# Attention scores: the query's low part against the key's high half alone, on 64 rows per component

### What is the reference?

```python
def differential_attention(q, k, v, lam, sub_g, lam_init):
    ...
    qs = q * jnp.asarray(ATT_QK_DIM ** -0.5, q.dtype)      # 4 heads, 2 components, 64 wide
    ...
    def block(q_blk):
        sc = jnp.einsum('bqhcd,bkhcd->bhcqk', q_blk, k, preferred_element_type=jnp.float32)
        p = jax.nn.softmax(sc, axis=-1)
        w = p[:, :, 0] - lam * p[:, :, 1]
        return jnp.einsum('bhqk,bkhe->bqhe', w.astype(v.dtype), v)
```

### Which lines change?

The low query pieces (c, half) are written only for c == half: two instead of four per 512 queries, each onto the rows of its own component. The four high matmuls of a unit stand first, component 0 then 1, each on 128 rows. Behind them come four low matmuls on 64 rows each, key blocks outside and components inside, adding to the same banks; the two components' finish signals come with the last key block. The product of low query and low key is no longer computed. The wait ahead of the high matmuls is now for the high query pieces, and the wait for the low ones stands ahead of the low matmuls.

```diff
--- before.py
+++ after.py
@@ -564,11 +564,10 @@
 
                 def q_lo(a, pieces):
                     h, i = (4 * a) // nt, (4 * a) % nt
-                    for c_, half in pieces:
-                        pool.wait_ge(qhi_done, 4 * (t0 + a) + Q_PIECES.index((c_, half)) + 1)
+                    for c_ in [c_ for c_, half in pieces if c_ == half]:
+                        pool.wait_ge(qhi_done, 4 * (t0 + a) + Q_PIECES.index((c_, c_)) + 1)
                         rows = slice(64 * c_, 64 * c_ + 64)
-                        pool.tensor_tensor(qhl[64 * half:64 * half + 64, a % 2, 2 + c_, :],
-                                           qT[rows, h, i * P:i * P + BLK],
+                        pool.tensor_tensor(qhl[rows, a % 2, 2 + c_, :], qT[rows, h, i * P:i * P + BLK],
                                            qhl[rows, a % 2, c_, :].bitcast(F32), ALU.subtract).then_inc(qlo_done, 1)
 
                 q_lo(0, Q_PIECES)
@@ -1898,19 +1897,26 @@
                     U = 4 * t0 + u
                     if u < 4 * nt:
                         h, i = u // nt, u % nt
+                        sl = qhl[:, (u // 4) % 2, :, (u % 4) * P:(u % 4 + 1) * P]
                         for c_ in range(2):
                             if i == 0:
                                 pe.wait_ge(klo_done, 2 * (HEADS * s + h) + c_ + 1)
                             if u % 4 == 0:
-                                pe.wait_ge(qlo_done, 4 * (t0 + u // 4) + 2 * c_ + 2)
+                                pe.wait_ge(qhi_done, 4 * (t0 + u // 4) + 2 * c_ + 2)
                             if u:
                                 pe.wait_ge(exp_done, 2 * (U - 1) + c_ + 1)
                             for q in range(L // BLK):
-                                kk = khl[:, h % 2, c_, q * BLK:(q + 1) * BLK]
-                                sl = qhl[:, (u // 4) % 2, :, (u % 4) * P:(u % 4 + 1) * P]
-                                mm(pb[2 * c_ + q], sl[:, c_, :], kk, start=True, stop=False)
-                                last = mm(pb[2 * c_ + q], sl[:, 2 + c_, :], kk, start=False, stop=True)
-                            last.then_inc(sc_done, 1)
+                                mm(pb[2 * c_ + q], sl[:, c_, :], khl[:, h % 2, c_, q * BLK:(q + 1) * BLK],
+                                   start=True, stop=False)
+                        if u % 4 == 0:
+                            pe.wait_ge(qlo_done, 2 * (t0 + u // 4) + 2)
+                        for q in range(L // BLK):
+                            for c_ in range(2):
+                                rows = slice(64 * c_, 64 * c_ + 64)
+                                last = mm(pb[2 * c_ + q], sl[rows, 2 + c_, :],
+                                          khl[rows, h % 2, c_, q * BLK:(q + 1) * BLK], start=False, stop=True)
+                                if q == L // BLK - 1:
+                                    last.then_inc(sc_done, 1)
                     if 2 <= u <= 4 * nt + 1:
                         w, W = u - 2, U - 2
                         pe.wait_ge(wg_done, W + 1)
```

### What did one profiled run look like?

How to read it: one execution, slowest core, us unless ns; L and a number is a source line. 1 busy time by engine, 2 the same in 40 slices (tenths; PEclk the granted TensorE clock), 3 DMA queues, 4 the chain that set the end, 5 groups by cost and what they waited for, 6 DMA issues and landing times.

```text
span 2088.3 us, 31729 instructions
## 1 busy us (share of the span) xinstructions
PE 1911.9 (92%) x11632; PEld 1693.0 (81%) x11632; DVE 1486.4 (71%) x2220; ACT 1072.5 (51%) x1533; POOL 545.0 (26%) x395
## 2 busy tenths in 40 slices
PE   5998997898889989878885999999999999999994
PEld 5887875787669988656675899999999999999994
DVE  3123795997776654989666777777777788787785
ACT  3233335887572333248533556655555556555564
POOL 2434345330771123353511011111101101111111
PEclk9999998999999989989896899999999999999997
DMA  5223221000013332120133677777777777777886
GB/s 194 82 85 127 101 81 61 1 1 1 16 64 134 142 115 98 61 81 1 38 115 152 212 263 257 252 250 240 244 238 250 258 250 251 263 242 269 285 280 224
DMA packets 60898, 327.68 MB, mean 157 GB/s; under 512 B 6608, under 2 KB 12880, under 8 KB 30224
## 3 DMA queue, kind: packets, MB, share of 16 engines
q1 hardware_dynamic: 44496, 267.06, 36.0%
q0 software_dynamic: 16320, 59.52, 9.7%
HBM read 291.16 MB, written 35.39 MB: 156 GB/s over the span
## 4 chain that ended last, share of the span: by engine, by line
PE 75%; DVE 15%; issue 3%; ACT 2%; DMA 2%; POOL 1%; DVEq 0%; ACTq 0%; POOLq 0%
PE psum L2192 18%; PE psum L1818 10%; PE psum L1819 10%; PE psum L1820 10%; PE psum L2193 8%; PE psum L2215 2%; PE psum L2214 2%; PE psum L1930 2%; PE psum L1911 1%; DVE ostat L1378 1%; PE psum L2046 1%; PE psum L1920 1%; PE psum L1912 1%; DVE topi L1197 1%; DVE affT L1198 1%
## 5 line engine op out<-in xcount | busy, mean ns | idle before, releaser
L2192 PE MATMUL psum<-xT,whi 128*128 128x384 f32 x1024 | 296.2, 361 | 1.2 <-DVE xT L1793 1.2
L2192 PE MATMUL psum<-xT,whi_x 128*128 128x384 f32 x1024 | 293.7, 359 | 0.0
L1818 PE MATMUL psum<-ht_hi,whi 128*128 128x512 f32 (+1 forms) x648 | 257.7, 398 | 20.8 <-DVE ht_lo L1189 12.5
L1727 DVE TENSOR_TENSOR wlo_x<-wraw_x,whi_x 128x2048 fp32r<-128x2048 f32 x96 | 218.5, 2288 | 57.6 <-ACT whi_x L1109 57.6
L2193 PE MATMUL psum<-xT,wlo 128*128 128x192 f32 x1024 | 257.6, 252 | 0.0
L2193 PE MATMUL psum<-xT,wlo_x 128*128 128x192 f32 x1024 | 256.4, 250 | 0.0
L540 POOL TENSOR_TENSOR wlo<-wraw,whi 128x2048 fp32r<-128x2048 f32 x39 | 184.6, 4733 | 252.4 <-ACT whi L761 252.4
L1819 PE MATMUL psum<-ht_lo,whi 128*128 128x512 f32 (+1 forms) x648 | 245.9, 379 | 0.0
L1820 PE MATMUL psum<-ht_hi,wlo 128*128 128x512 f32 (+1 forms) x648 | 245.9, 379 | 0.0
L1727 DVE TENSOR_TENSOR wlo<-wraw,whi 128x2048 fp32r<-128x2048 f32 x94 | 213.7, 2286 | 17.0 <-ACT whi L1109 17.0
L2193 PEld LDWEIGHTS psum<-xT,wlo 128*128 128x128 f32 x1024 | 197.2, 193 | 0.6
(11 more groups left out here) (365 smaller groups left out, 4454.3 us busy)
## 6 DMA issues: line engine op xcount, KB each, us to landing
wraw<-moe_chunks SPq DMA_DIRECT2D x96, 1024.0 KB, 5.0
wraw_x<-moe_chunks SPq DMA_DIRECT2D x96, 1024.0 KB
wraw<-w_in_chunks SPq DMA_DIRECT2D x39, 1024.0 KB, 4.9
wraw<-w_out_chunks SPq DMA_DIRECT2D x8, 1024.0 KB, 6.2
xin<-x POOLq DMA_DIRECT2D x12, 512.0 KB, 5.2
acc_scratch<-x POOLq DMA_DIRECT2D x12, 512.0 KB, 2.9
h_scratch<-h POOLq DMA_DIRECT2D x12, 512.0 KB, 3.7
fin<-acc_scratch SPq DMA_DIRECT2D x11, 512.0 KB, 9.6
```

Of the source, the lines that this page charges most:

```text
L1727: tt(moe_lo[i % 4], moe_raw[i % 4].rearrange("p (k n) -> p k n", k=KT), moe_hi[i % 4].bitcast(F32), ALU.subtract).then_inc(w_lo_done, 1)
L1818: mm(out, wh, xh, start=first, stop=False, **kw)
L2192: mm(bank[:, 0:2 * TOK], hi[:, k, cols], xT[:, k, :], start=(k == 0), stop=False)
```

### What were the times without the change?

| | |
|---|---|
| median of 3 runs | 2090.96 us (2089.66 to 2092.32) |
| the profiled execution's own time | 2090.12 us |
| its span in the trace | 2088.3 us |
| PE busy over the span | 1911.9 us (92%) |
| DVE busy | 1486.4 us (71%) |
| ACT busy | 1072.5 us (51%) |
| POOL busy | 545.0 us (26%) |
| attention loop, sample | scores from 341.4 us on, last product with v ends near 512 us |
| attention loop, prompt | first low query piece 923.3 us, last scores 984 us |

### Faster or slower?

New time over old: 1.0074, so slower.

The changed kernel takes 2106.28 us (median of four runs, 2103.54 to 2109.05) beside 2091.11 us for the kernel before (now the median of four runs, 2089.66 to 2092.32): ratio 1.0074, 95% interval 1.0061 to 1.0086. It is slower by 15.2 us. The profiled execution took 2108.85 us, 2.6 us above its median.

A forecast was written before the change was run, and what follows sets the result against it. The prediction took the attention loop to be paced by TensorE and the round trip between engines at nearly the same level. Losses of +7 and +1 us and two gains of about 2 gave about +4: 2095 us, range 2087 to 2104.

The forecast's parts named there:

- the loop: Attention loop: maximum 0 waits for exponential 1 of the unit before, closing a loop of about 4.8 to 5.0 us.
- the two starts: Starts of the sample's and prompt's loops: gain about 2 us, since scores no longer wait for four low pieces.
- settled units of the sample: Sample's attention loop: 24 settled units lose about 0.3 us each, +7 us.
- its first eight: First units of the sample's attention loop: a loss of +1 us.
- the prompt's units: Prompt's attention loop: 16 units gain about 2 us from GpSimd getting out of VectorE's way.
- all other stages: Rest of the kernel: the prediction's sum held no term for it.
- the size of the loop: Sample's attention loop: about 4.8 to 5.0 us a unit, where the average was 4.76.
- the change of rows: TensorE, before component 0's last low matmul ends: an allowance of 0 to 0.15 us.
- The low matmuls do run side by side: TensorE's low halves, on different rows and banks: each pair runs together; if not, loop 5.2 us, end about 2103.
- TensorE's own work: Attention loop: falls by about two matmul steps of 0.23 us, from 4.5 to about 4.05 us a unit.

### Why the prediction missed

Words used here: a unit is one pass of the attention loop (one head, 128 queries). Its scores have two components, 0 and 1; each gets high and low matmuls, then a maximum on VectorE, then an exponential on ScalarE. "Full rows" are low matmuls on all 128 rows, with zeros in the 64 rows that aren't needed. The old order runs component 0's high and low matmuls, then component 1's; the new order runs both high parts, then both low parts. A free unit is one that no other work on ScalarE, VectorE or GpSimd disturbs.

**The main cause: the new order puts more of a unit's work behind the wait for exponential 1 of the unit before, and that lengthens the loop of maximum, exponential and scores.** With full rows and two low pieces, the old order takes 2076.9 us and the new one 2099.5, +22.7 us; a free unit of the sample grows from 4.53 to 5.11 us. Moving only that wait ahead of component 0's low matmuls, with every matmul in its old place, costs 15.3 us (2092.2) and makes the unit 5.0 us, though there the transposes, not the maximum, are what the next exponential waits for last. In the profiled executions the new order adds 17.3 us to the sample's units and the moved wait 13.4; the two starts lose 4.0 by the order and nothing by the moved wait. From the kernel before to the changed one the medians go in four steps: grouping the matmuls by high and low within a component, with the wait for the high pieces, -2.7 us; two low pieces in place of four, -11.3; the new order, +22.7; 64 rows in place of 128 for the low matmuls, +6.7 (sum 15.4, with the kernel before measured again in each set). The changed kernel took 2106.3 us, 15.2 above the kernel before, because the last two are larger than what halving the low pieces gave.

**Named rightly: the loop.** The prediction said that maximum 0 would wait for exponential 1 of the unit before and that the loop would no longer be TensorE's. In the changed kernel a free unit takes 5.04 to 5.13 us, and the exponentials wait for the maximum 19 times between 385 and 500 us, where before it was 4 times.

**The sum, term by term.** In us; measured in the profiled executions, whose spans differ by 18.7 where the medians differ by 15.2:

| term | forecast | measured |
|---|---|---|
| settled units of the sample | +7 | +11.0 |
| its first eight | +1 | +1.7 |
| the two starts | -2 | +2.6 |
| the prompt's units | -2 | -2.2 |
| all other stages | none | +5.6 |

**The first step that failed: the size of the loop.** It was put at 4.8 to 5.0 us and a settled unit's loss at 0.3 us. Measured, the settled intervals average 5.19 instead of 4.71, a loss of 0.48. From component 1's first high matmul to the start of component 0's last low one, 0.71 us for three matmul steps and 0 to 0.15 for the change of rows had been taken; in the unit from 428.48 to 433.57 us it was 1.00. Each of the three steps took 0.32 to 0.34 us instead of 0.24: the one behind the wait for exponential 1, which takes 0.33 with full rows too, the one at the change of rows, and the one behind the change. With the last matmul and the hand-over it was 1.43 us to maximum 0. Among the units that other engines disturb, one of eight rose from 4.57 to 5.64 us, more than a free one. In it VectorE's small multiply ahead of the weighting took 1.81 us instead of 0.22, beside a low key piece on GpSimd, which the change leaves as it is:

```profile
412.80 2.36 POOL L561 TENSOR_TENSOR khl<-kT,khl 64x1024 fp32r<-64x1024 f32 x1 [0.47 <-ACT khl L868]
...
413.37 1.81 DVE L1346 SCALAR_TENSOR_TENSOR ostat<-ostat,rsum,lamt 128x1 f32<-128x1 f32 x1
```

**The second step that failed, with the wrong sign: the starts.** They were to gain 2 us, since four low pieces no longer stand ahead. They lost: from ScalarE's first high piece to the first exponential, 9.7 us instead of 8.1 in the sample and 7.0 instead of 6.0 in the prompt. With the same low matmuls on 64 rows in the old order it is 7.6 and 5.3, so the order made the loss. Component 0 used to be scored, reduced and exponentiated while component 1's operands were still being made; in the new order its low part stands behind component 1's high part there too, and in the sample that waited for VectorE's low keys of component 1:

```profile
343.63 1.22 PE L1909 MATMUL psum<-khl,qhl 128*128 128x512 f32 x2 [0.89 <-DVE khl L1370]
```

**The low matmuls do run side by side, and it saves little here.** Four of them on 64 rows took 0.73 us from first start to last end, four on 128 rows 1.09. That part held. But TensorE's own work was to fall from 4.5 to 4.05 us a unit, and its busy time, averaged over eight units, was 4.67 a unit before and 4.79 in the changed kernel; beside the new order with full rows (4.86) the pairs save 0.08 and not 0.45. The two pairs start 0.34 us apart, where matmuls on full rows follow each other every 0.23. And each change between 128 and 64 rows costs 0.1 to 0.2 us, counted over the step at the change and the one behind it: from the first of two high matmuls behind a wait to the first low one it is 0.66 us against 0.57 with full rows, and from two pairs of low ones to the transposes 0.67 against the 0.46 that two steps take. The Trainium skill, "TensorEngine Tiling (Array Packing)", section "Tiling Modes", says that changing the tiling mode drains TensorE and that different tiles can run in parallel; this trace agrees with both, and gives the drain a price. In the new order the free unit is 5.04 to 5.13 us with 64 rows and 5.07 to 5.16 with 128, so the pairing gave 0.03 us on the path. The median is 6.7 us higher with 64 rows. The profiled executions are 9.5 apart: 2.3 of that is in the prompt's units (54.1 instead of 51.8 from first to last), where a unit has only one pair between its changes of rows and a free one takes 3.19 us instead of 3.00; nearly all else lies in stages that neither kernel changes, 5.0 of it between the two loops. In the old order, where rows change four times a unit and nothing is paired, 64 rows cost 28.6 us (2105.5 against 2076.9) with TensorE busy throughout.

**Right by luck: the prompt's units.** The prompt's gain from the low pieces was put at 2 us, and its units gained 2.2. But putting the four pieces back in the kernel with the old order and full rows costs 11.3 us by the medians and 6.0 in the profiled executions, 5.3 of it in the prompt's units. The new order took 0.6 of that gain back, and the 64 rows 2.3. While GpSimd worked on a low piece, VectorE's weighting took 2.31 us instead of 1.28:

```profile
425.23 2.62 POOL L570 TENSOR_TENSOR qhl<-qT,qhl 64x512 fp32r<-64x512 f32 x2 [3.28 <-ACT qhl L877]
...
426.63 2.31 DVE L1350 SCALAR_TENSOR_TENSOR prob<-prob,ostat 128x1024 f32<-128x1024 f32 x1
```

The Trainium skill, "SBUF — State Buffer", section "SBUF: two separate sides", says that a VectorE operation with two SBUF inputs and a GpSimd operation that reads SBUF take turns at a shared pair of ports, a whole instruction at a time. The rows agree: this weighting starts 0.05 us behind the second of the two subtractions (426.58 to 427.86) and ends 1.08 us behind its end, nearly a whole free weighting, and every slow weighting of the settled units does the same.

**Left open.** The stages outside attention have the same work in all kernels, yet differ by a few us between the profiled executions, so no term above is known better than that. The stage between the two loops took from 419.8 to 424.8 us in the seven profiled executions, and it was longest where TensorE's granted clock stood longest at its lower level, 0.5 (1.2 GHz): 38.0 us of 419.8 with the new order and full rows, 41.5 of 421.5 in the kernel before, 48.4 of 424.8 in the changed kernel. Why the clock fell for longer there isn't shown.

### What carries over to other kernels?

When a loop runs over several engines, look which wait each matmul stands behind before regrouping them: work of one half moved behind the wait of the other half joins the round trip even if TensorE has less to do. The same holds at the start of the loop, where the halves' operands become ready one after the other. Here putting matmuls side by side by rows did not pay with one or two pairs per change of rows, in a loop that the maximum ended last; longer runs of 64-row matmuls were not measured. And test the parts of a change apart: by the medians one part was worth 11 us and the new order cost 22.7, and the old order with full rows and half the low pieces, its other rows zero, is 13.4 us faster than the kernel before.

### What did the runs show of the hardware that was not expected?

A change between 128-row and 64-row matmuls cost 0.1 to 0.2 us each way, part of it in the matmul step behind the change (0.33 us instead of 0.23), and four changes a unit kept TensorE busy for 42.3 of 42.3 us where the same number of matmuls on full rows left a free unit at 4.5 us. A lone wait moved ahead by two matmuls cost 15.3 us (2092.2 us against 2076.9), as much as the whole change, though TensorE's matmuls and their order were the same. Each VectorE weighting that began just behind the start of a GpSimd subtraction ended 1.08 us behind that subtraction's end, 2.3 us long instead of 1.28.
